# Two parts of the input in one 512-column matmul, halves added outside PSUM, in an FFN of fp32 split matmuls

## The chip, the cores and the metric

The kernel runs on one core of a Trainium2 chip. The metric is device time in microseconds for one execution, as the median over runs. TensorE (PE) does the matmuls, VectorE (DVE) and ScalarE (ACT) the elementwise work, GpSimd (POOL) and SyncE (SP) start DMAs; each engine runs its own instruction list and waits on semaphores.

## The reference

A sequence of 256 tokens of width 1024 goes through two layers of a first block (FFN, four kinds of attention merged by gates, FFN) and two layers of a second block (FFN, dilated attention or retention, FFN). All is fp32. There are eight FFNs; each is, after an RMS norm,

```python
def swiglu(x, w_gate, w_up, w_down):
    return (jax.nn.silu(x @ w_gate) * (x @ w_up)) @ w_down
```

with `w_gate`, `w_up` of 1024 x 2816 and `w_down` of 2816 x 1024. The result is added to the residual stream with a factor of 0.5 (in the second block after a norm of its own).

## The kernel before

**Split operands.** TensorE takes fp32r operands, which keep fewer bits than fp32. So each fp32 operand is split into a high part (a copy rounded to fp32r, made by ScalarE) and a low part (the operand less its high part, made by DVE). A product is then three matmuls into the same place in PSUM: high weights times high input, high weights times low input, low weights times high input. `uTh` and `uTl` are the two parts of the normed and transposed input, 128 partitions x 8 blocks `k` of 256 tokens each; `stationary_weights` issues the three matmuls for one block of 128 x 128 weights, with the weights as the stationary operand (loaded anew for each matmul) and 256 token columns moving.

**Weights.** All weights come as one stream of slots of 128 x 3072 floats, 1.5 MB each, through a ring of four buffers. SP loads slot c+4 when PE signals (`ring_used`) that slot c is done. For an FFN a slot holds, for 128 hidden columns, 1024 floats of gate weights, 1024 of up and 1024 of down. `high(c)` is one of two buffers for high parts, `low(c)` is written over the ring buffer itself.

**An FFN** works on 22 tiles of 128 hidden columns. PE's order is: gate and up of tile 0; a small matmul `root_row` that spreads the norm's scale over a row; four matmuls that zero the PSUM banks 0 to 3, in which the output of 256 x 1024 gathers over all tiles; then for each tile t gate and up of t+1, followed by down of t; at the end the last two downs. Gate and up of a tile are 2 parts x 8 blocks x 3 matmuls; both parts share one bank (4 or 5, by turns), 256 columns each. Down is 12 matmuls of 512 columns (L845).

DVE and ScalarE work through the tiles in order. For tile g: ScalarE takes the high part of the down weights of slot c (L1444) and DVE the low part (L1774). When gate and up are done (`gu_ready`), DVE scales both by the norm's row, out of PSUM into `gu` (L1779); ScalarE applies Silu to the gate (L1446); DVE multiplies with the up part (L1783); ScalarE takes the high part of the product (L1448) and DVE the low part (L1786), which signals `hidden_ready` for PE's down. Then ScalarE and DVE take the high and low part of the gate and up weights of slot c+2 (L1453 and L1791), and the latter signals `lo_ready` for PE's gate and up two tiles on. After the last tile DVE adds the output to the residual stream `h` (L1807; in the second block L1822 and L1828 with squares on ScalarE between), and the next stage's norm begins with transposes of `h` on PE (L810), whose PSUM banks in front of an FFN are 5, 6, 7 and 0.

In tile 0 the first eight blocks wait one by one for DVE's low part of the input (L1742), and DVE copies the scale row out of PSUM (L1764) ahead of the first scaling.

Of the kernel before, what the change touches and what calls it, by code (L numbers as in the profile page):

```python
# [10 lines left out]
F32R = mybir.dt.float32r  # L11
# [4 lines left out]
P = 128  # L16
# [150 lines left out]
def build(nc, stream, x_rows, norm_gT_2, gains_2, table_2, pick_2, ret_const, decay, norm_gT, mla_gT, sinks, posT, lam, subln, table_1, consts, flip_dram, pick_1, out):  # L167

    ctx = ExitStack()
    with ctx:  # L170
# [13 lines left out]
        xn = sb("xn", [P, TT, D])  # L184
        uTh = sb("uTh", [P, KD, SEQ], F32R)
        uTl = sb("uTl", [P, KD, SEQ], F32R)
        hid_hi = sb("hid_hi", [P, 2, SEQ], F32R)
# [52 lines left out]
        gu = work_all[:, 1024:2048].rearrange("p (n a c) -> p n a c", n=2, a=2)  # L240
        mT_2 = row[:, :, :].rearrange("p a b -> p (a b)")[:, 0:KD * SEQ].rearrange("p (k t) -> p k t", k=KD)
        flatY = yR[:, :, :, :].rearrange("p a b c -> p (a b c)")
        qR = flatY[:, 0:TT * 768].rearrange("p (t n) -> p t n", t=TT)
# [96 lines left out]
        uT_act_ready = sem("uT_act_ready")  # L340
        gu_ready = sem("gu_ready")
        silu_ready = sem("silu_ready")
        prod_ready = sem("prod_ready")
# [417 lines left out]
        def _(pe):  # L761
# [62 lines left out]
            def ffn(f, c0, p, last_of_all=False):  # L824

                def gate_up(c, t, i=None, first=False):
                    split_weights(c, i)
                    for part in range(2):
                        for k in range(KD):
                            if first and part == 0:  # L830
                                pe.wait_ge(uT_dve_ready, KD * p + k + 1)
                            last = stationary_weights(ps[:, 4 + t % 2, part * SEQ:(part + 1) * SEQ], c,
                                                      slice(part * D + k * P, part * D + (k + 1) * P), k,
                                                      k == 0, k == KD - 1)
                    last.then_inc(gu_ready, 1)
# [18 lines left out]
                gate_up(c0, 0, first=True)  # L854
                root_row(p, 7)
                for b in range(4):
                    pe.matmul(ps[:, b, :], zero_bf[:, :], zero_bf[:, 0:1].to_broadcast([1, 512]),
                              start=True, stop=False, skip_group_check=True)
# [338 lines left out]
            def dilated_pieces(c0, hp, ns, p):  # L1197
                for n in ns:
# [13 lines left out]
                    if hp == 0 and n == 3:  # L1212
                        pe.wait_ge(row_ready, 1)
                        for tt in range(TT):
# [186 lines left out]
        def _(act):  # L1401
# [31 lines left out]
            def ffn(f, c0):  # L1433
                def tile(g, i=None):
# [7 lines left out]
                    elif SPLIT_INDEX[c] >= 2:  # L1442
                        act.wait_ge(ring_used, emptied_before(c))
                    act.activation(high(c)[:, 2 * D:3 * D], ring[:, c % NS, 2 * D:3 * D], ACT.Copy).then_inc(down_hi, 1)  # L1444
                    act.wait_ge(gu_scaled, later(v))
                    act.activation(sil[:, g % 2, :], gu[:, g % 2, 0, :], ACT.Silu).then_inc(silu_ready, 1)  # L1446
# [266 lines left out]
        def _(dve):  # L1713
# [41 lines left out]
            def copy_row(p, bank, residues=False):  # L1755
# [3 lines left out]
                if residues:  # L1759
                    dve.tensor_copy(r_row[:, :].rearrange("p (r j) -> p j r", r=4),  # L1760
                                    src.rearrange("p (j r) -> p j r", r=4)).then_inc(row_ready, 1)
                    dve.wait_ge(row_ready, 1)
                else:
                    link(dve.tensor_copy(r_row[:, :], src))  # L1764

            def ffn(f, c0, p):
                def tile(g, i=None):
# [8 lines left out]
                    if i is None and g == 0:  # L1776
                        copy_row(p, 7)
                    dve.wait_ge(gu_ready, later(v))
                    dve.tensor_tensor(gu[:, g % 2, :, :], ps[:, 4 + g % 2, :].rearrange("p (a c) -> p a c", a=2),  # L1779
                                      r_row[:, :].rearrange("p (a c) -> p a c", a=1).to_broadcast([P, 2, SEQ]),  # L1780
# [795 lines left out]
```

## Time and profile before

| | us |
|---|---|
| median of 3 runs | 3060.45 (3059.64 to 3062.14) |
| the profiled execution | 3062.16 |
| its span, first to last instruction | 3060.4 |
| PE busy | 2904.5 (95%) |
| DVE busy | 1683.4 (55%) |
| ACT busy | 1222.1 (40%) |
| POOL busy | 88.2 (3%) |

The mean granted TensorE clock is 0.976 of full speed. DMA moves 488.50 MB, 160 GB/s on average. Matmuls overlap each other in the pipeline, so the time that one of them shows (288 ns for 256 columns) is longer than the distance between two starts; the starts are what counts. A row of the chain tells for each stretch of time which work the end of the program waited for.

### The profile page before, as it was taken

The numbers are of one execution on the slowest core, as the hardware profiler recorded it, in microseconds if no ns is written. First come the engines' busy times: TensorE is split into PE (matmuls) and PEld (weight loads), VectorE is DVE, ScalarE is ACT, GpSimd is POOL, SyncE is SP. The second block draws the span as 40 slices with busy tenths as digits, with TensorE's granted clock in tenths as the row PEclk, the third lists the DMA queues.
The fourth block names the chain that finished last, engine by engine and source line by source line (L and its number), as shares of the span: only waits on it lengthen the run. The fifth ranks groups of instructions, "written<-read, shape, count | busy, mean of one in ns | idle before, by whom it ended". The sixth has DMA issues, their size and how long they took to land.

```text
span 3060.4 us, 46670 instructions
## 1 busy us (share of the span) xinstructions
PE 2904.5 (95%) x19462; PEld 2616.1 (85%) x19462; DVE 1683.4 (55%) x2543; ACT 1222.1 (40%) x1725; POOL 88.2 (3%) x135
## 2 busy tenths in 40 slices
PE   7999799999999979999999999999999998997998
PEld 7988788799899878879989989996998998883798
DVE  5555466455655536636565554444556555552555
ACT  4443344244444434424444443323444443441443
POOL 1000000000000000000010001100000000000000
PEclk9999899999999989999999999999999999998999
DMA  6544233445455424346555544333454544431453
GB/s 234 186 177 160 109 126 143 159 158 184 170 186 185 174 104 145 125 159 222 185 169 184 186 164 136 132 132 116 169 185 163 184 185 152 161 145 62 156 186 125
DMA packets 49047, 488.50 MB, mean 160 GB/s; under 512 B 6480, under 2 KB 6576, under 8 KB 10520
## 3 DMA queue, kind: packets, MB, share of 16 engines
q1 hardware_dynamic: 43192, 470.44, 42.0%
q0 software_dynamic: 5728, 16.25, 1.8%
q8 instruction: 94, 1.54, 0.2%
q14 instruction: 33, 0.27, 0.0%
HBM read 485.47 MB, written 1.19 MB: 159 GB/s over the span
## 4 chain that ended last, share of the span: by engine, by line
PE 86%; DVE 7%; ACT 4%; issue 2%; DMA 1%; POOL 0%; DVEq 0%; ACTq 0%; SPq 0%; POOLq 0%
PE ps L794 64%; PE ps L845 14%; ACT ring_hi L1408 2%; DVE ring_lo L1725 2%; PE ps L810 1%; PE ps L1244 1%; PE ps L1053 1%; PE ps L1262 1%; DMA ring<-stream_dram 1%; PE ps L1252 1%; DMA norm_g<-norm_gT_dram 1%; DVE ring_lo L1791 1%; PE ps L1239 0%; PE ps L1159 0%; ACT ring_hi L1453 0%
## 5 line engine op out<-in xcount | busy, mean ns | idle before, releaser
L794 PE MATMUL ps<-uTh,ring_hi 128*128 128x256 f32 x4176 | 1202.3, 288 | 20.7 <-DVE qkT L1840 7.1
L794 PE MATMUL ps<-uTl,ring_hi 128*128 128x256 f32 x4176 | 1184.7, 284 | 0.0
L794 PE MATMUL ps<-uTh,ring_lo 128*128 128x256 f32 x4176 | 1184.2, 284 | 0.0
L794 PEld LDWEIGHTS ps<-uTh,ring_hi 128*128 128x128 f32 x4176 | 804.4, 193 | 48.2 <-issue 17.8
L794 PEld LDWEIGHTS ps<-uTl,ring_hi 128*128 128x128 f32 x4176 | 804.4, 193 | 7.6 <-issue 0.5
L794 PEld LDWEIGHTS ps<-uTh,ring_lo 128*128 128x128 f32 x4176 | 803.7, 192 | 0.0
L1791 DVE TENSOR_TENSOR ring_lo<-ring,ring_hi 128x2048 fp32r<-128x2048 f32 x174 | 399.0, 2293 | 242.7 <-ACT ring_hi L1453 242.7
L1725 DVE TENSOR_TENSOR ring_lo<-ring,ring_hi 128x3072 fp32r<-128x3072 f32 (+1 forms) x100 | 297.3, 2974 | 325.2 <-ACT ring_hi L1408 325.1
L1446 ACT ACTIVATE work_all<-work_all 128x256 f32<-128x256 f32 x176 | 73.6, 418 | 756.0 <-DVE work_all L1779 756.0
L1408 ACT ACTIVATE ring_hi<-ring 128x3072 fp32r<-128x3072 f32 (+1 forms) x100 | 245.4, 2454 | 300.6 <-DMA ring<-stream_dram 153.9
L1453 ACT ACTIVATE ring_hi<-ring 128x2048 fp32r<-128x2048 f32 x174 | 330.7, 1901 | 1.7 <-DMA ring<-stream_dram 1.5
L845 PE MATMUL ps<-ring_hi,hid_hi 128*128 128x512 f32 x704 | 277.0, 393 | 0.0
L845 PE MATMUL ps<-ring_lo,hid_hi 128*128 128x512 f32 x704 | 276.0, 392 | 0.0
L845 PE MATMUL ps<-ring_hi,hid_lo 128*128 128x512 f32 x704 | 273.9, 389 | 0.0
L1779 DVE TENSOR_TENSOR work_all<-ps,r_row 128x512 f32<-128x512 f32 x176 | 121.6, 691 | 183.6 <-PE ps L794 183.4
L1774 DVE TENSOR_TENSOR ring_lo<-ring,ring_hi 128x1024 fp32r<-128x1024 f32 x176 | 214.4, 1218 | 1.3 <-ACT ring_hi L1444 1.3
L794 PE MATMUL ps<-ring_hi,uTh 128*128 128x384 f32 (+1 forms) x512 | 174.0, 340 | 15.4 <-DVE ring_lo L1725 10.5
L1444 ACT ACTIVATE ring_hi<-ring 128x1024 fp32r<-128x1024 f32 x176 | 183.7, 1044 | 0.7 <-PE ps L845 0.7
L794 PE MATMUL ps<-ring_hi,uTl 128*128 128x384 f32 (+1 forms) x512 | 171.1, 334 | 0.0
L794 PE MATMUL ps<-ring_lo,uTh 128*128 128x384 f32 (+1 forms) x512 | 171.1, 334 | 0.0
L845 PEld LDWEIGHTS ps<-ring_hi,hid_lo 128*128 128x128 f32 x704 | 132.2, 188 | 28.9
L845 PEld LDWEIGHTS ps<-ring_hi,hid_hi 128*128 128x128 f32 x704 | 132.9, 189 | 25.2 <-DVE hid_lo L1786 2.2
(278 smaller groups left out, 2834.0 us busy)
## 6 DMA issues: line engine op xcount, KB each, us to landing
ring<-stream_dram SPq DMA_DIRECT2D x299, 1536.0 KB, 6.4
mlaT_all<-bias_vectors POOLq DMA_DIRECT2D x32, 96.0 KB, 2.9
bias<-gains_dram POOLq DMA_DIRECT2D x5, 512.0 KB, 7.6
yR<-bias_vectors POOLq DMA_DIRECT2D x1, 2048.0 KB, 10.5
mlaT_all<-bias_vectors POOLq DMA_DIRECT2D x32, 64.0 KB, 2.9
row<-ret_const_dram POOLq DMA_DIRECT2D x1, 1280.0 KB, 5.7
h<-x_rows_dram POOLq DMA_DIRECT2D x2, 512.0 KB, 11.8
yR<-gains_dram POOLq DMA_DIRECT2D x2, 512.0 KB, 9.8
```

What stands on the lines that cost most here:

```text
L794: m = pe.matmul(out_, lhsT, rhs, start=start, stop=stop, **kw)
L810: last = pe.transpose(ps[:, banks[kp], j * SEQ + tt * P:j * SEQ + tt * P + P], h[:, tt, k * P:(k + 1) * P], ident)
L845: last = pe.matmul(ps[:, tt * 2 + half, :], x, w[:, cols], start=False, stop=final and x is x_lo, skip_group_check=True)
L1053: last = pe.transpose(ps[:, 2 + j, b * P:(b + 1) * P], probs_sb[:, j, b * P:(b + 1) * P], ident)
L1408: act.activation(split_part(c, high(c)), split_part(c, ring[:, c % NS, :]), ACT.Copy)\
L1444: act.activation(high(c)[:, 2 * D:3 * D], ring[:, c % NS, 2 * D:3 * D], ACT.Copy).then_inc(down_hi, 1)
L1446: act.activation(sil[:, g % 2, :], gu[:, g % 2, 0, :], ACT.Silu).then_inc(silu_ready, 1)
L1453: act.activation(high(c)[:, 0:2 * D], ring[:, c % NS, 0:2 * D], ACT.Copy).then_inc(hi_ready, 1)
L1725: dve.tensor_tensor(split_part(c, ring_lo[:, c % NS, :]), split_part(c, ring[:, c % NS, :]), split_part(c, high(c).bitcast(F32)), ALU.subt ...
L1774: dve.tensor_tensor(ring_lo[:, c % NS, 2 * D:3 * D], ring[:, c % NS, 2 * D:3 * D], high(c)[:, 2 * D:3 * D].bitcast(F32), ALU.subtract)
L1779: dve.tensor_tensor(gu[:, g % 2, :, :], ps[:, 4 + g % 2, :].rearrange("p (a c) -> p a c", a=2), r_row[:, :].rearrange("p (a c) -> p a c", ...
L1791: dve.tensor_tensor(ring_lo[:, c % NS, 0:2 * D], ring[:, c % NS, 0:2 * D], high(c)[:, 0:2 * D].bitcast(F32), ALU.subtract).then_inc(lo_rea ...
```

## The change

For one part and one block k, the high weights now meet both parts of the input in a single matmul of 512 columns. For this `uTh` and `uTl` become the two halves of one tile `uT`, next to each other for each k. The first 256 columns of a bank gather high times high, the other 256 high times low; low weights times high input go to the first 256 as before. Gate and up then need a bank each, and two tiles are in work, so banks 4 to 7 are used. The halves are joined outside TensorE: ScalarE copies the second halves of both banks into `gu_low`, DVE adds them to the first halves into `gu`, waits for that on a semaphore, and then does the scaling from `gu`.

As bank 7 is no longer free, `root_row` goes through bank 3, and the zeroing matmul of that bank waits until DVE has copied the row (`row_ready`). That semaphore now counts over all stages, so other waits on it have new values.

```diff
-        uTh = sb("uTh", [P, KD, SEQ], F32R)
-        uTl = sb("uTl", [P, KD, SEQ], F32R)
+        uT = sb("uT", [P, KD, 2, SEQ], F32R)
+        uTh, uTl = uT[:, :, 0, :], uT[:, :, 1, :]
...
+        gu_low = work_all[:, 2048:2560].rearrange("p (a c) -> p a c", a=2)
...
-                            last = stationary_weights(ps[:, 4 + t % 2, part * SEQ:(part + 1) * SEQ], c,
-                                                      slice(part * D + k * P, part * D + (k + 1) * P), k,
-                                                      k == 0, k == KD - 1)
+
+                            cols, bank = slice(part * D + k * P, part * D + (k + 1) * P), ps[:, 4 + 2 * (t % 2) + part, :]
+                            mm(bank, high(c)[:, cols], uT[:, k, :, :].rearrange("p a t -> p (a t)"), k == 0, False,
+                               skip_group_check=True)
+                            last = mm(bank[:, 0:SEQ], low(c)[:, cols], uTh[:, k, :], False, k == KD - 1,
+                                      skip_group_check=True)
...
-                root_row(p, 7)
+                root_row(p, 3)
                 for b in range(4):
+                    if b == 3:
+                        pe.wait_ge(row_ready, p + 1)
                     pe.matmul(ps[:, b, :], zero_bf[:, :], zero_bf[:, 0:1].to_broadcast([1, 512]),
                               start=True, stop=False, skip_group_check=True)
...
-                        pe.wait_ge(row_ready, 1)
+                        pe.wait_ge(row_ready, p + 1)
...
+                    act.wait_ge(gu_ready, later(v))
+                    act.activation(gu_low, ps[:, 4 + 2 * (g % 2):6 + 2 * (g % 2), SEQ:2 * SEQ], ACT.Copy)\
+                        .then_inc(gu_halved, 1)
                     act.wait_ge(gu_scaled, later(v))
...
-                    dve.wait_ge(row_ready, 1)
                 else:
-                    link(dve.tensor_copy(r_row[:, :], src))
+                    dve.tensor_copy(r_row[:, :], src).then_inc(row_ready, 1)
+                dve.wait_ge(row_ready, p + 1)
...
-                        copy_row(p, 7)
-                    dve.wait_ge(gu_ready, later(v))
-                    dve.tensor_tensor(gu[:, g % 2, :, :], ps[:, 4 + g % 2, :].rearrange("p (a c) -> p a c", a=2),
+                        copy_row(p, 3)
+                    dve.wait_ge(gu_halved, later(v))
+                    dve.tensor_tensor(gu[:, g % 2, :, :], ps[:, 4 + 2 * (g % 2):6 + 2 * (g % 2), 0:SEQ],
+                                      gu_low, ALU.add).then_inc(gu_summed, 1)
+                    dve.wait_ge(gu_summed, later(v))
+                    dve.tensor_tensor(gu[:, g % 2, :, :], gu[:, g % 2, :, :],
                                       r_row[:, :].rearrange("p (a c) -> p a c", a=1).to_broadcast([P, 2, SEQ]),
                                       ALU.mult).then_inc(gu_scaled, 1)
```

## Rows read from the trace of the kernel before

**Rows 1.** The page, shares of the chain that ended last, by line

```profile
PE ps L794 64%; PE ps L845 14%; ACT ring_hi L1408 2%; DVE ring_lo L1725 2%; PE ps L810 1%; PE ps L1244 1%; PE ps L1053 1%; PE ps L1262 1%; DMA ring<-stream_dram 1%; PE ps L1252 1%; DMA norm_g<-norm_gT_dram 1%; DVE ring_lo L1791 1%; PE ps L1239 0%; PE ps L1159 0%; ACT ring_hi L1453 0%
```

**Rows 2.** The chain inside the first FFN: start us, us, engine and line

```profile
104.44 2.75 PE ps L845 x12
107.19 5.75 PE ps L794 x48
...
115.69 5.75 PE ps L794 x48
```

**Rows 3.** Window of eleven tiles: PE, PEld, DVE, ACT, POOL busy; clock, DMA, GB/s

```profile
104.48:197.98 93.50, 93.50 (x661) 88.10 (x660) 54.71 (x55) 39.51 (x44) 0.00 (x0) 1.00 0.51 185
```

**Rows 4.** Timeline of DVE, one tile: start, us; idle before and releaser in brackets

```profile
104.48 0.69 DVE L1779 TENSOR_TENSOR work_all<-ps,r_row 128x512 f32<-128x512 f32 x1 [1.18 <-PE ps L794]
...
110.59 1.22 DVE L1774 TENSOR_TENSOR ring_lo<-ring,ring_hi 128x1024 fp32r<-128x1024 f32 x1
112.98 0.69 DVE L1779 TENSOR_TENSOR work_all<-ps,r_row 128x512 f32<-128x512 f32 x1 [1.18 <-PE ps L794]
```

**Rows 5.** The chain at the end of the first FFN

```profile
206.48 0.70 DVE work_all L1779
...
208.54 1.92 ACT ring_hi L1453
...
210.49 2.29 DVE ring_lo L1791
212.78 1.81 DVE h L1807 x3
```

**Rows 6.** Timeline of PE, one tile: down, then gate and up

```profile
197.78 0.40 PE L845 MATMUL ps<-ring_hi,hid_hi 128*128 128x512 f32 x1
...
199.17 0.39 PE L845 MATMUL ps<-ring_hi,hid_hi 128*128 128x512 f32 x1
...
200.53 0.28 PE L794 MATMUL ps<-uTh,ring_hi 128*128 128x256 f32 x1
...
206.28 0.40 PE L845 MATMUL ps<-ring_hi,hid_hi 128*128 128x512 f32 x1
```

**Rows 7.** Timeline of PE, matmuls of 384 columns after the first FFN

```profile
218.05 0.34 PE L794 MATMUL ps<-ring_lo,uTh 128*128 128x384 f32 x1
...
226.03 0.34 PE L794 MATMUL ps<-ring_hi,uTl 128*128 128x384 f32 x1
```

**Rows 8.** Groups of ScalarE by shape: busy us, mean ns, idle before

```profile
L1624 ACT ACTIVATE work_all<-ps 128x384 f32<-128x384 f32 x72 | 32.3, 487 | 108.7 <-PE ps L1053 108.0
...
L1502 ACT ACTIVATE work_all<-ps,small 128x512 f32<-128x512 f32 x32 | 22.0, 688 | 124.5 <-DVE small L1858 124.5
...
L1554 ACT ACTIVATE yR<-ps 128x512 f32<-128x512 f32 x4 | 2.4, 597 | 5.6 <-PE ps L952 5.6
```

**Rows 9.** Timeline of DVE, start of the first FFN

```profile
29.56 0.42 DVE L1764 COPY r_row<-ps 128x256 f32<-128x256 f32 x1 [1.53 <-PE ps L821]
30.02 0.69 DVE L1779 TENSOR_TENSOR work_all<-ps,r_row 128x512 f32<-128x512 f32 x1
...
37.25 0.68 DVE L1779 TENSOR_TENSOR work_all<-ps,r_row 128x512 f32<-128x512 f32 x1
```

**Rows 10.** Who waited for L1786, hidden's low part: us, times

```profile
  PEld ps L845: 2.2, 8
```

**Rows 11.** The chain at the sixth FFN's end: last down but one, wide copy

```profile
2310.18 2.76 PE ps L845 x12
...
2321.35 1.93 ACT ring_hi L1453
```

**Rows 12.** Timeline of PE, zeroing at the start of the first FFN

```profile
29.45 1.04 PE L857 MATMUL ps<-zero_bf 1*128 1x512 bf16 x4
```

**Rows 13.** Timeline of ScalarE, start of the first FFN

```profile
26.25 1.28 ACT L1446 ACT_TABLE_LOAD   x1
```

**Rows 14.** What ended idle time ahead of L1453: us, times

```profile
  DMA ring<-stream_dram: 1.5, 3
```

More of the change, by code:

```diff
@@ L341, in build @@
         gu_ready = sem("gu_ready")
+        gu_halved = sem("gu_halved")
+        gu_summed = sem("gu_summed")
         silu_ready = sem("silu_ready")
```

## The prediction

> **What bounds the kernel now.** I began with the chain that ended last, on the page: 64% of the span in it is the matmul helper at L794 and 14% the down matmuls at L845 [rows 1]. L794 serves other stages too, so I went into the middle of one FFN. There the chain of work alternates 5.75 us of gate and up (48 matmuls) with 2.75 us of down (12 matmuls), and no other engine comes between [rows 2]; in eleven such tiles PE is busy 93.5 of 93.5 us, at a granted clock of 1.00, its 2.4 GHz level [rows 3]. The tile period is 8.50 us, and 176 tiles (8 FFNs of 22) make about half of the span. VectorE works through its own list once in that period and then idles 1.18 us, waiting for PE's gate and up [rows 4]. So in the middle of an FFN only PE's time counts; VectorE comes second, not far behind.
>
> At an FFN's end this turns round. The chain there goes from the last gate and up through the scaling on DVE, Silu, the product, the high part, ScalarE's 2048-wide copy, DVE's 2048-wide subtraction, and only then the add into h that starts the next stage [rows 5]. The tail is a DVE and ScalarE chain, eight times.
>
> **What PE gains.** For each of the 16 pairs of part and k in a tile, three loads with matmuls of 256 columns become one of 512 and one of 256. Columns stay the same (768); one load and one matmul go. The question is what a matmul costs beyond its columns. From the first gate-and-up matmul at 200.53 to the first down matmul at 206.28 are 48 steps: 0.1198 us each [rows 6]. At 2.4 GHz 256 columns take 0.1067, so 0.0131 is cost per load and matmul. The same comes out at 384 columns: 46 steps from 218.05 to 226.03 are 0.1735 each, 0.0135 over 0.160 [rows 7]. The 512-column form appears in the trace as down, with a new load for each matmul as in the new code. Its twelve steps from 197.78 to 200.53 are 0.2292 each; but the first six take 0.2317 and the last six 0.2267 [rows 6], and the last are 0.0133 over 0.2133, as at the other widths. I can't name what slows the first six. A pair now costs 3 x 0.1198 = 0.3594, afterwards 0.1198 + 0.2292 = 0.3490 or 0.1198 + 0.2267 = 0.3465: a gain of 0.0104 or 0.0129. I take the middle, 0.0117, and keep both ends.
>
> The count is 176 x 16 = 2816. In tile 0 of each FFN the first eight k wait one by one for DVE's low part of the input, so I count no gain there: 2816 - 64 = 2752. Gain 2752 x 0.0117 = **32.2 us** (28.6 to 35.5). The period becomes 8.50 - 16 x 0.0117 = 8.31.
>
> A rule of the Trainium skill speaks against the change ("TensorE: Matmul & The Clock Gate", section on the back-to-back issue gap): at full clock a matmul costs its columns over 2.4 GHz plus about 2.5 ns. By the rule one matmul less per pair gives 2752 x 0.0025 = 6.9 us, by the rows 32.2; the rows show 13 ns at three widths, and they decide.
>
> **What ScalarE and VectorE get.** Each tile adds a ScalarE copy of the low halves, 128x512 out of PSUM, and a DVE add of 128x512; the scaling now reads SBUF. The copy doesn't exist before. Nearest rows: a 128x512 plain copy out of PSUM at L1554 takes 0.597 us, one with an operand from `small` at L1502 0.688, one of 384 columns 0.487 [rows 8]. I take 0.60. The add has the form of today's scaling, 0.69 us from PSUM [rows 4]; the trace's 1024 and 2048 wide subtractions from SBUF, 1.22 and 2.29 us [rows 4, 5], lie on the same line per element, so the scaling itself stays at 0.69. DVE's wait for its own add: the copy of the row scale at 29.56 lasts 0.42 and the instruction waiting for it starts at 30.02 [rows 9], so about 0.04.
>
> Throughput first. Where DVE is late it shows its own loop: at the start of the FFN the scaling at 30.02 is followed by the next at 37.25 without a wait for PE, 7.23 us [rows 9]. Add and wait make it 7.23 + 0.73 = 7.96, against a period of 8.31: DVE still idles 0.35 us. ScalarE's new copy needs only the matmuls, and its busy time of 39.51 in 93.50 us [rows 3] becomes some 4.2 us of 8.31, so in DVE's loop it doesn't add. The first tiles start late by about 1.5 us and catch up 0.35 each.
>
> Latency next. Gate and up to hidden grows by 0.60 + 0.73 + 0.02 for the extra handover = **1.35 us** (1.18 to 1.44 with the ends above: the copy at 0.487 as for 384 columns and no handovers, or at 0.688 [rows 8]). In mid-FFN what waits for it has cover: hidden's high part is ready 2.06 us after the scaling starts [rows 5], its low part one short DVE instruction later, and down needs them only after the previous down (2.75) and the next gate and up (5.57). The low weights for the gate and up after next are ready at about 110.6, where DVE goes on to its next subtraction [rows 4], and PE gets to them at 115.69 [rows 2]; 5.1 us of cover, 3.7 left. Bank reuse hangs on the same signal. If that cover were gone, each microsecond would be paid in every tile.
>
> At the FFN's end there is no cover. PE already waits there for the low part of hidden, 2.2 us over the eight ends [rows 10], and the next stage starts after DVE's list [rows 5]: 1.35 goes onto the path each time. At the sixth FFN's end the chain passes through a weight load instead, and ScalarE's wide copy starts when that has landed, at 2321.35 [rows 11]. By the other ends it could have started at 2312.95 (the end of a down) + 5.75 + 2.08 (206.46 to 208.54) = 2320.8, so about 0.5 us is absorbed there. Loss 8 x 1.35 - 0.5 = **10.3 us** (8.9 to 11.0).
>
> **Smaller edits.** The row scale now passes through bank 3, and the fourth zeroing matmul waits for DVE's copy of it. Four zeroings run from 29.45 for 1.04 us [rows 12]; a 512-column matmul shows 0.39 to its end [rows 6], so they start 0.22 apart and the fourth at about 30.10; the copy is done at 29.98 [rows 9]. Behind this wait stand the fourth zeroing and gate and up of tile 1. I take 0.5 us over eight FFNs, with 0 to 2.4 as bounds (0.3 each if the queue restarts late). DVE would have held up nothing else: it was waiting for PE ahead of that copy. The Silu table load, 1.28 us [rows 13], falls behind the new copy if it is placed next to Silu: from about 29.5 to 30.8, and Silu can't start before 30.02 + 0.73 + 0.72 = 31.5. The new layout of uT keeps runs of 256 and of 128 contiguous; the counts at row_ready change values of waits that exist. Both: nothing. Weight loads: ScalarE waited 1.5 us in all for them at L1453 [rows 14], 2% more rate is asked for, and the copy comes 1.1 us later after down than now, so also nothing; bound 0 to 1.5.
>
> **Sum** on the profiled execution: 3062.16 - 32.2 + 10.3 + 0.5 = 3040.8. It stands 1.7 us above the median of the runs, 3060.45, so I predict **3039 us**. Its own range: gain 28.6 to 35.5, tail 8.9 to 11.0, zeroing 0 to 2.4, that is 15 to 27 net, 3034 to 3046.
>
> **Rivals.**
> - *DVE becomes the bound.* If add, wait and handovers make its loop longer than 8.31, it paces the FFN, and as the FFN ends on DVE's list the lag isn't forgiven: 21 periods x 8 = 168 times the excess. It turns the change slower where the loop passes 8.31 + 21/168 = 8.44, that is 0.48 above my 7.96. At 8.6 it would be about 3088. For it: the margin is only 0.35. Against: each duration has a row of the same size, and DVE's back-to-back loop is seen, not added up. Chance 0.09 (0.03 of it still faster, 0.01 same, 0.05 slower).
> - *A matmul less saves nothing.* The excess would belong to the columns, not to the instruction, and the long matmul would take 2 x 0.1198; the gain is 0 and the tail is paid: 3060.45 + 10.8 = 3071. For it: the first six of down, at 0.2317, go half of the way. Against: equal excess at 256, 384 and 512 columns in all other rows. Chance 0.06 (0.02 same, 0.04 slower). By the Trainium skill's 2.5 ns per matmul, in the section above, it would come to an estimated 3064.
> - *The tail is hidden anyway*: the next stage waits for something else, and the 10.3 isn't paid: 3029. Against: [rows 5]. Chance 0.05.
> - *The weight load is what paces 256 columns*, and 512 columns hide it whole: 0.2133 for the long one gives a gain of 0.0263 x 2752 = 72, so 2999. Against: down's 0.2267 with the same loads. Chance 0.04.
>
> **How the numbers follow.** Likeliest case 0.76. About 0.2% (6 us) is what a measurement of this kernel can tell from none. Faster 0.76 + 0.03 + 0.05 + 0.04 = 0.88, same 0.01 + 0.02 = 0.03, slower 0.05 + 0.04 = 0.09. The range 3027 to 3056 holds the likeliest case, the hidden tail and the mild end of a DVE bound; it leaves out the rest of that rival, the matmul that saves nothing and the load, together 0.16.
>
> **What would show it.** In mid-FFN a tile period of 8.29 to 8.33; two starts of a pair 0.347 to 0.349 apart; DVE idle before the add about 0.3 us, its releaser ScalarE's new copy. The copy near 0.60, the add 0.69. At an FFN's end PE idles about 1.6 us before the last down, and the last gate and up stands 1.35 us further from the first add into h. PE instructions fall by 2816. I am wrong if DVE never idles in mid-FFN, if a pair takes over 0.355, or if PE waits inside the loop for hidden or low weights.

## The result, and the profile after

The changed kernel takes 3051.0 us (median of 7 runs, 3049.47 to 3052.72), against 3060.45 for the kernel before in the same session (7 runs, 3059.07 to 3062.14). The ratio is 0.9968, with a 95% interval of 0.9957 to 0.9979: 9.45 us faster, where 21 were forecast. The profiled execution took 3051.32 us over a span of 3049.6.

The page first: its line of engines, and the group of ScalarE's new copy.

```profile
PE 2886.1 (95%) x16646; PEld 2465.3 (81%) x16646; DVE 1803.4 (59%) x2719; ACT 1326.3 (43%) x1901; POOL 88.5 (3%) x135
...
L1454 ACT ACTIVATE work_all<-ps 128x512 f32<-128x512 f32 x176 | 105.3, 598 | 375.0 <-PE ps L797 375.0
```

The matmuls went from 19462 to 16646, so the 2816 that were to go are gone, and the copy lasts 598 ns. The question is what the missing matmuls gave. Here is the chain of work, in the middle of the first FFN and at its end (start us, us, engine and line):

```profile
103.31 2.75 PE ps L851 x12
106.05 5.64 PE ps L797 x32
...
198.30 5.66 PE ps L797 x32
...
203.98 0.61 ACT work_all L1454
...
204.61 0.70 DVE work_all L1790
...
205.34 0.70 DVE work_all L1793
...
211.52 1.81 DVE h L1821 x3
```

Against [rows 2], gate and up went from 5.75 to 5.64 us. Down is unchanged at 2.75, so the period is 8.39 us, not 8.31. At the end, from the first instruction after the last gate and up (203.98) to the first add into h (211.52) are 7.54 us, against 212.78 - 206.48 = 6.30 in [rows 5]. That end is not typical: ScalarE's wide copy took 1.92 us there in the kernel before, and 1.82 at the second end. The second end, before and then after:

```profile
793.17 0.70 DVE work_all L1779
...
799.36 1.81 DVE h L1807 x3
```

```profile
788.17 0.61 ACT work_all L1454
...
795.70 1.81 DVE h L1821 x3
```

There it is 799.36 - 793.17 = 6.19 before and 795.70 - 788.17 = 7.53 after, so 1.34 us are lost.

The timeline of PE shows the new pairs one by one (start, us, operation, tiles, shape). A matmul's duration overlaps the next, so starts are to be compared.

```profile
97.50 0.39 PE L797 MATMUL ps<-uT,ring_hi 128*128 128x512 f32 x1
97.73 0.28 PE L797 MATMUL ps<-uT,ring_lo 128*128 128x256 f32 x1
97.84 0.40 PE L797 MATMUL ps<-uT,ring_hi 128*128 128x512 f32 x1
...
103.14 0.40 PE L851 MATMUL ps<-ring_hi,hid_hi 128*128 128x512 f32 x1
```

Sixteen pairs from 97.50 to 103.14 are 0.3525 us each. The distances between starts in the trace, in ns, settle into a rhythm over three pairs: 232, 118, 241, 120, 236, 113. The 512 columns cost 236 on average and the 256 columns 117, where 227 to 229 and 119.8 had gone into the sum.

DVE, in the middle of the first FFN (idle before and releaser in brackets):

```profile
103.97 0.69 DVE L1790 TENSOR_TENSOR work_all<-ps,work_all 128x512 f32<-128x512 f32 x1 [0.35 <-ACT work_all L1454]
104.70 0.69 DVE L1793 TENSOR_TENSOR work_all<-work_all,r_row 128x512 f32<-128x512 f32 x1
```

Add and scaling take 0.69 each, 0.04 apart, and DVE idles 0.35 us waiting for ScalarE's copy. DVE isn't the bound.

Two more places. First, who waited for DVE's low part of hidden (us, times); then the zeroing matmuls at the first FFN's start, from the timeline of PE.

```profile
  PEld ps L851: 13.1, 8
```

```profile
29.34 1.04 PE L865 MATMUL ps<-zero_bf 1*128 1x512 bf16 x4
30.31 0.50 PE L797 MATMUL ps<-uT,ring_hi 128*128 128x512 f32 x1
```

The wait of weight loads for hidden's low part grew from 2.2 [rows 10] to 13.1 us over the eight FFN ends, 1.36 each. The next gate and up starts 30.31 - 29.34 = 0.97 us after the first zeroing. The kernel before has the same 0.97 from the first zeroing to the next gate and up, and so it is at all eight FFN starts; the new wait for the row costs nothing.

**Where the 9.45 us came from.** In 21 of an FFN's 22 tiles gate and up is 0.11 us shorter, so the period falls from 8.500 to 8.387: 168 x 0.113 = 19.0 us gained. Tile 0 gains nothing: from the end of DVE's first low part of the input to the first zeroing it takes 7.29 us in the mean of eight, 7.26 before. For the ends, a measure that all share is the time from the first down matmul behind the last gate and up to DVE's first instruction of the next stage. It was 6.30 us at ends two to five and seven and is 7.65; at the eighth 4.49 and 5.84. So 1.24 at the first end, 1.35 at each of these six, and 0.7 at the sixth (below) make 10.0 lost. Net 9.0, against 9.45 measured (6 to 13 by the interval). By the starts of down matmuls, the stretches from the first down to the last down of each run of FFNs last 1455.5 us together before and 1446.5 after: 9.0 of the 10.8 us by which the two profiled executions differ.

### The profile page after: what moved, and what is told of

It reads as the page before. It is cut to its first block, busy times and chain, and to the rows that moved or that the text cites. A ratio compares the mean times of both kernels' runs of the same rounds, so it can differ in the third digit from the quotient of the medians.

```text
span 3049.6 us, 41390 instructions
## 1 busy us (share of the span) xinstructions
PE 2886.1 (95%) x16646; PEld 2465.3 (81%) x16646; DVE 1803.4 (59%) x2719; ACT 1326.3 (43%) x1901; POOL 88.5 (3%) x135
## 4 chain that ended last, share of the span: by engine, by line
PE 85%; DVE 7%; ACT 4%; issue 2%; DMA 1%; POOL 0%; DVEq 0%; ACTq 0%; SPq 0%; POOLq 0%
PE ps L797 64%; PE ps L851 14%; ACT ring_hi L1416 2%; DVE ring_lo L1736 2%; PE ps L1252 1%; PE ps L813 1%; PE ps L1061 1%; PE ps L1270 1%; PE ps L1260 1%; DMA norm_g<-norm_gT_dram 1%; DVE ring_lo L1805 1%; PE ps L1247 0%; PE ps L1167 0%; ACT ring_hi L1464 0%; DMA ring<-stream_dram 0%
## 5 line engine op out<-in xcount | busy, mean ns | idle before, releaser
L797 PE MATMUL ps<-uT,ring_hi 128*128 128x512 f32 (+1 forms) x5536 | 1523.8, 347 | 20.9 <-DVE qkT L1854 7.1
L797 PE MATMUL ps<-uT,ring_lo 128*128 128x256 f32 x4176 | 1179.3, 282 | 0.0
L797 PEld LDWEIGHTS ps<-uT,ring_hi 128*128 128x128 f32 x5536 | 963.7, 192 | 171.4 <-issue 16.9
L797 PEld LDWEIGHTS ps<-uT,ring_lo 128*128 128x128 f32 x4176 | 797.8, 191 | 6.2
L797 PE MATMUL ps<-ring_hi,uT 128*128 128x384 f32 (+1 forms) x1024 | 264.7, 338 | 15.3 <-DVE ring_lo L1736 10.0
L1454 ACT ACTIVATE work_all<-ps 128x512 f32<-128x512 f32 x176 | 105.3, 598 | 375.0 <-PE ps L797 375.0
L797 PEld LDWEIGHTS ps<-ring_hi,uT 128*128 128x128 f32 x1024 | 187.2, 192 | 17.8 <-DVE ring_lo L1736 11.5
L797 PE MATMUL ps<-ring_lo,uT 128*128 128x384 f32 (+1 forms) x512 | 171.5, 335 | 0.0
L851 PEld LDWEIGHTS ps<-ring_hi,hid_hi 128*128 128x128 f32 x704 | 132.1, 188 | 43.8 <-DVE hid_lo L1800 13.1
L1790 DVE TENSOR_TENSOR work_all<-ps,work_all 128x512 f32<-128x512 f32 x176 | 121.6, 691 | 51.5 <-ACT work_all L1454 50.8
L851 PEld LDWEIGHTS ps<-ring_lo,hid_hi 128*128 128x128 f32 x704 | 132.2, 188 | 21.0
```

Of the source, the lines that this page charges most:

```text
L797: m = pe.matmul(out_, lhsT, rhs, start=start, stop=stop, **kw)
L851: last = pe.matmul(ps[:, tt * 2 + half, :], x, w[:, cols], start=False, stop=final and x is x_lo, skip_group_check=True)
L1454: act.activation(gu_low, ps[:, 4 + 2 * (g % 2):6 + 2 * (g % 2), SEQ:2 * SEQ], ACT.Copy)\
L1790: dve.tensor_tensor(gu[:, g % 2, :, :], ps[:, 4 + 2 * (g % 2):6 + 2 * (g % 2), 0:SEQ], gu_low, ALU.add).then_inc(gu_summed, 1)
```

## Experiments

Medians of the kernel before in these sessions: 3061.7 us for e1 to e3 (14 runs), 3060.99 for e5 and e6 (9 runs).

**e1: three matmuls again, with all the new work of ScalarE and DVE.** It pays the tail and takes PE's gain away.

```diff
-mm(bank, high(c)[:, cols], uT[:, k, :, :].rearrange("p a t -> p (a t)"), k == 0, False,
-   skip_group_check=True)
+mm(bank[:, 0:SEQ], high(c)[:, cols], uTh[:, k, :], k == 0, False, skip_group_check=True)
+mm(bank[:, SEQ:2 * SEQ], high(c)[:, cols], uTl[:, k, :], False, False, skip_group_check=True)
```

> Everything of the change but its point: the halves have their own columns, banks and the ScalarE copy and DVE add, and bank 3 carries the row, but high weights times the two parts of the input stay two matmuls of 256 columns, as before. Theory (the tail is what the new elementwise work costs, mid-FFN is PE's): 48 starts 0.120 apart and an 8.50 us period as before, each FFN's end some 1.25 us later, 3070 us (3067 to 3073). Rival (new work or banks slow PE in mid-FFN, which is why a pair came out at 0.3525 and not 0.3477): starts over 0.120 apart here too, period over 8.50, 3080 us or more.

Measured: 3068.79 us (9 runs), ratio 1.0023 (1.0013 to 1.0033), slower by 7.1. Its chain, mid-FFN and at the first end:

```profile
107.37 5.75 PE ps L797 x48
...
206.66 0.61 ACT work_all L1454
...
214.20 1.81 DVE h L1821 x3
```

Gate and up is back at 5.75, to the digit what [rows 2] show, with the new ACT and DVE work beside it; the end is 7.54 as in the changed kernel. So the new work doesn't slow PE, and the tail alone costs 4 to 10 us by the interval. In the trace, the stretches from first to last down that lasted 1455.5 us before last 1466.3 here, 10.8 more. The missing part of the gain has to lie in the matmuls themselves.

**e2: the same matmuls, eight of 512 and then eight of 256 for each part.** Only the order differs.

```diff
                             mm(bank, high(c)[:, cols], uT[:, k, :, :].rearrange("p a t -> p (a t)"), k == 0, False,
                                skip_group_check=True)
+                        for k in range(KD):
+                            cols = slice(part * D + k * P, part * D + (k + 1) * P)
                             last = mm(bank[:, 0:SEQ], low(c)[:, cols], uTh[:, k, :], False, k == KD - 1,
                                       skip_group_check=True)
```

> The changed kernel with another order inside a part: the eight 512-column matmuls first, then the eight of 256 columns. Theory (alternating widths cost extra; in a run of one width a matmul costs its columns plus 13 ns): starts settle at 0.2267 and 0.120, gate and up takes about 5.55 to 5.60 us instead of 5.64, period 8.30 to 8.35, gain 7 to 16 us over the changed kernel: 3035 to 3044 us. Rival (the price belongs to the columns, whatever their order, or to work on the other engines): gate and up stays at 5.64, 3051 us within 3.

Measured: 3041.32 us (5 runs), ratio 0.9939 (0.9926 to 0.9953). From its chain and its timeline of PE (xN: so many matmuls in a row):

```profile
103.03 2.75 PE ps L853 x12
105.77 5.56 PE ps L797 x32
```

```profile
105.61 1.98 PE L797 MATMUL ps<-uT,ring_hi 128*128 128x512 f32 x8
107.42 1.11 PE L797 MATMUL ps<-uT,ring_lo 128*128 128x256 f32 x8
108.38 2.00 PE L797 MATMUL ps<-uT,ring_hi 128*128 128x512 f32 x8
110.22 1.12 PE L797 MATMUL ps<-uT,ring_lo 128*128 128x256 f32 x8
```

Gate and up is 5.56, so a pair is 0.3475, the forecast's middle. Same columns, same loads, same count: order alone is worth 0.08 us per tile. Over 168 tiles that is 13 us, of which 9.7 show in the medians; e5 says where part of it stays. The first eight, behind down's 512 columns, take 107.42 - 105.61 = 1.81 us; the second eight, behind 256 columns, 110.22 - 108.38 = 1.84. The distances between starts show why: the first five after a change from 256 to 512 columns take 233, 236, 228, 233 and 230 ns, and then 227. Over 227 each, that is some 27 ns, once per group.

**e3: the last tile of each FFN in the old form** (three matmuls into one bank, no copy, no add), everything else as changed.

```diff
+                    if c == c0 + FT - 1:
+                        for part in range(2):
+                            for k in range(KD):
+                                last = stationary_weights(ps[:, 6, part * SEQ:(part + 1) * SEQ], c,
+                                                          slice(part * D + k * P, part * D + (k + 1) * P), k,
+                                                          k == 0, k == KD - 1)
+                    else:
...
+                    if g < FT - 1:
+                        dve.wait_ge(gu_halved, later(v - f))
...
+                    else:
+                        dve.wait_ge(gu_ready, v)
+                        src = ps[:, 6, :].rearrange("p (a c) -> p a c", a=2)
```

> The changed kernel with the last tile of each FFN in the old form: three matmuls of 256 columns into one bank, no ScalarE copy and no add, scaling straight from PSUM. Theory (the longer chain at each FFN's end costs 1.25 us, eight times): the last gate and up to the first add into h shrinks to 6.3 us as before, PE's wait before the last down falls from 1.2 to 0.3 us, minus 10 us plus 8 x 0.11 for the slower last tile: 3042 us (3039 to 3045). Rival (the ends are not on the path, the loss sits elsewhere): 3051 us within 3.

Measured: 3040.95 us (5 runs), ratio 0.9934 (0.9921 to 0.9948). The group of down's weight loads (busy us, mean ns, then idle before and what ended most of it):

```profile
L858 PEld LDWEIGHTS ps<-ring_hi,hid_hi 128*128 128x128 f32 x704 | 132.2, 188 | 33.2 <-DVE hid_lo L1813 2.8
```

The wait for hidden's low part falls from 13.1 to 2.8 us over the eight ends, near the 2.2 of [rows 10]. From the first down matmul behind the last gate and up to DVE's first instruction of the next stage it takes 6.39 us at seven ends, against 7.65 in the changed kernel. The time falls by 10 us, about what the tail had cost. With e1 this shows the tail from both sides.

**e4: TensorE alone**, one stretch of matmuls after another, each with its own pattern of widths; the rest of the computation is left out. This program and e7 to e9 ran once each, so what counts in them is how steadily a pattern repeats within its stretch. Three of the stretches:

```diff
+            for n in range(96):
+                pe.matmul(ps[:, 1, 0:SEQ], (hi, hi, lo)[n % 3][:, W[n // 3 % 16]], narrow(n // 3), **go(n, 95))
+            for n in range(N):
+                pe.matmul(ps[:, 2, :], hi[:, W[n % 16]], wide(n), **go(n, N - 1))
+            for n in range(N):
+                pe.matmul(ps[:, 3, :], hi[:, W[n % 16]], wide(n), start=n == 0, stop=False, skip_group_check=True)
+                pe.matmul(ps[:, 3, 0:SEQ], lo[:, W[n % 16]], narrow(n), start=False, stop=n == N - 1, skip_group_check=True)
...
```

> The disputed cost by itself: PE alone, no DMA and no work on ScalarE or DVE while it runs; everything else of the computation is left out. Stretches, each load anew: 256 columns; 256 with high, high, low weights; 512; 512 and 256 by turns; eight and eight; by turns with the second input from another tile and into another bank; by turns with 64 weight columns; 384; by turns with a zero input; 512 and 384 by turns. Theory (alternating widths cost, inside PE): 0.120, 0.120, 0.2267, a pair of 0.353 by turns, 0.347 for eight and eight, 0.1735 for 384. Rival 1 (other engines' memory traffic slows it): a pair of 0.347 by turns as well. Rival 2 (the price belongs to the columns): 256 at 0.120, 512 near 0.24 in every order. If the weight load is what hurts behind a short matmul, 64 weight columns bring the pair to 0.347 or below; if two streams meet in one memory tile or bank, the other tile and bank do; if the array's load of data does, the zero input does.

The first matmul of six of the ten stretches, from the timeline of PE:

```profile
51.86 0.39 PE L238 MATMUL ps<-uT,hi 128*128 128x512 f32 x1
...
63.15 0.40 PE L242 MATMUL ps<-uT,hi 128*128 128x512 f32 x1
...
85.66 0.39 PE L249 MATMUL ps<-uT,hi 128*64 128x512 f32 x1
...
96.54 0.34 PE L252 MATMUL ps<-uT,hi 128*128 128x384 f32 x1
...
107.63 0.39 PE L254 MATMUL ps<-uZ,hi 128*128 128x512 f32 x1
...
118.73 0.39 PE L257 MATMUL ps<-uT,hi 128*128 128x512 f32 x1
```

The granted clock is 1.00 from 33.06 to 118.73, the 2.4 GHz level. By turns, 32 pairs take 63.15 - 51.86 = 11.29 us, 353 ns each, as in the kernel, with no other engine at work: the loss arises without them. The other stretches, per pair: 353 with a bank and a tile for each width, so neither sharing one matters; 350 in groups of eight; 347 by turns where all input is zero (118.73 - 107.63 = 11.10), which I had not expected; and 340 where only 64 weight columns are loaded each time (96.54 - 85.66 = 10.88; 227 and 113 ns). Matmuls of one width alone take 120 ns at 256 columns, also with two high and one low part as weights, 173.4 at 384 and, after the first five, 227 at 512. In the last stretch 512 and 384 columns by turns take 413 a pair (237 and 176), where the widths alone would make 400.

So the load has a part in it: half the weight columns make the 256-column matmul 113 ns instead of 120. And something chose between 353 and 347.

**e5: all sixteen matmuls of 512 columns, then all sixteen of 256.**

```diff
                             mm(bank, high(c)[:, cols], uT[:, k, :, :].rearrange("p a t -> p (a t)"), k == 0, False,
                                skip_group_check=True)
+                    for part in range(2):
+                        bank = ps[:, 4 + 2 * (t % 2) + part, :]
+                        for k in range(KD):
+                            cols = slice(part * D + k * P, part * D + (k + 1) * P)
                             last = mm(bank[:, 0:SEQ], low(c)[:, cols], uTh[:, k, :], False, k == KD - 1,
                                       skip_group_check=True)
```

> The changed kernel with all sixteen 512-column matmuls of a tile first, then all sixteen of 256. In the grouped run every change from 256 to 512 columns was followed by five long starts (233, 236, 228, 233, 230 ns instead of 227), two such changes in a tile. Theory (the changes of width cost, some 20 ns each net): one change less per tile, gate and up 5.54 instead of 5.56 us, 176 x 0.02 = 3.5 us less than grouped: 3038 us (3035 to 3041). Rival (how the runs are cut makes no difference once they are runs): 3041 us.

Measured: 3037.66 us (5 runs), ratio 0.992 (0.9907 to 0.9934). Its chain:

```profile
105.27 5.54 PE ps L797 x32
```

One change of width less, and 5.54 us: 16 x (0.2267 + 0.1198) = 5.544. This kernel has the price that the forecast's upper gain used.

The time shows less of it than the tiles. 168 tiles x 0.10 would be 16.8 us against the changed kernel, and 13.3 came. Part of it is lost in tile 0, where DVE makes the low parts of the input one by one, some 0.4 us apart. The first eight matmuls of 512 columns, one behind the other, need them faster than that: PE and its weight loads wait for them 26 times in the tiles 0 of four FFNs, 5.5 us in all, against twice and 0.5 us in the changed kernel. From the end of the first low part to the first zeroing, tile 0 takes 7.64 us in the mean of eight instead of 7.29, 2.8 us in all. Tile 0 in pairs and the other tiles in groups was not run.

**e6: e5 and e3 together**, the fastest version.

```diff
+                    if c == c0 + FT - 1:
+                        for part in range(2):
+                            for k in range(KD):
+                                last = stationary_weights(ps[:, 6, part * SEQ:(part + 1) * SEQ], c,
...
+                    else:
+                        for part in range(2):
+                            bank = ps[:, 4 + 2 * (t % 2) + part, :]
+                            for k in range(KD):
...
+                        for part in range(2):
+                            bank = ps[:, 4 + 2 * (t % 2) + part, :]
+                            for k in range(KD):
```

> Sixteen and sixteen, and the last tile of each FFN in the old form of three matmuls of 256 columns without copy and add. If the two costs are apart from each other, the gains add up: 3051 - 13 (order) - 10 (ends) = 3028 us (3025 to 3032). Rival (with a shorter gate and up the last tile's list on DVE stands behind that of the tile before it, as the run with the old last tile began to show, and part of the gain at the ends is lost): 3031 to 3035 us.

Measured: 3030.52 us (4 runs, 3027.31 to 3034.62), ratio 0.9901 (0.9886 to 0.9917): 30 us faster than before. It lies between the two expectations: the ends gave 7.1 us more than e5, not 10, but the runs spread over 7 us, so the times don't decide. DVE at the first FFN's end:

```profile
199.74 2.29 DVE L1822 TENSOR_TENSOR ring_lo<-ring,ring_hi 128x2048 fp32r<-128x2048 f32 x1 [1.38 <-ACT ring_hi L1476]
201.95 1.22 DVE L1797 TENSOR_TENSOR ring_lo<-ring,ring_hi 128x1024 fp32r<-128x1024 f32 x1
203.08 0.69 DVE L1810 TENSOR_TENSOR work_all<-ps,r_row 128x512 f32<-128x512 f32 x1
...
209.17 2.48 DVE L1838 SCALAR_TENSOR_TENSOR h<-ps,h 128x512 f32<-128x512 f32 x4
```

The last scaling (203.08) comes without idle time behind the two subtractions of the tile before: DVE's own list, not PE, is now what the end waits for. It is so in e3 too, and it costs little: from the first down matmul behind the last gate and up to the next stage, both kernels take 6.38 to 6.39 us at seven ends, 0.08 to 0.09 over the 6.30 of the kernel before. So the trace speaks against the rival: e6 loses no more at the ends than e3. The sum of the gains left out that the old form of the last tile takes 0.21 us longer than e5's (8.50 and 8.29 with down): 8 x 0.21 = 1.7. The stretches from first to last down fall from 1431.9 in e5 to 1422.8, by 9.1 us.

**e7: TensorE alone, with other loads and inputs.** The stretches by turns that the text speaks of are, in order: one input for all, zeros, the same weights, runs of 2, 4 and 16, 64 weight columns for the long matmul alone, and for the short one alone.

```diff
+            for n in range(64):
+                pe.matmul(ps[0:64, 1, 0:SEQ], hi[:, n % 16 * P:n % 16 * P + 64], narrow(n), **go(n, 63))
...
+            for what, n, o in turns("Wn"):
+                pe.matmul(ps[0:64, 5, :] if what == "W" else ps[:, 6, 0:SEQ], hi[:, o:o + 64] if what == "W" else lo[:, o:o + P], wide(n) if what == "W" else narrow(n), start=n == 0, stop=n == N - 1, skip_group_check=True)
...
```

> PE alone once more; everything else of the computation is left out. With 64 weight columns a pair by turns took 340 ns (227 and 113) instead of 353, so the load is in it. Stretches: 256; 256 with 64 weight columns; 384 with 64; by turns with the same input columns every time; by turns with zeros from eight places; by turns with the same weight columns every time; runs of two, four and sixteen; by turns with 64 weight columns for the long matmul alone, and for the short one alone. Theory A (columns cost 1/16 over their number, 113, 170 and 227 ns, and a 128-column load costs on top wherever a short matmul can't hide it): 113 for 256 and 170 for 384 with 64 columns; by turns the pair falls to 340 if the load behind the short matmul, that of the long one's weights, is halved, and stays near 353 if the other one is. Theory B (a fixed 13 ns per matmul, and changes of width cost): 120 for 256 and 173 for 384 with 64 columns too, and both halves matter. Runs: a pair near 353 by twos, 350 by fours, 347 by sixteen in both. Data against places: if zeros from eight places give 347 like the zeros before and the same input columns give 353, it is the data; the other way round, it is the place.

The chain, one piece for each pattern: 64 matmuls or 32 pairs. The four shown are 256 columns with 64 weight columns, 384 columns with 64 weight columns, and by turns with 64 weight columns for the long matmul alone, and for the short one alone.

```profile
34.43 7.26 PE ps L245 x64
41.69 11.09 PE ps L247 x64
...
119.58 10.89 PE ps L261 x64
130.47 11.11 PE ps L263 x64
```

With 64 weight columns, 256 columns take 113.4 ns (7.26 / 64). By turns, halving the load of the long matmul gives 340 per pair (227 and 113), of the short one 347, which full loads give as well (e4, and below). The long matmul's weights are loaded while the short one streams, and it is the short one's step that shrinks, with its own load whole: it is the long one's load that isn't hidden. Missed: at 384 columns 64 weight columns change nothing (173.3; 170 was expected), so the load isn't all of the excess; and by turns with one input for all, zeros or the same weights all came out at 347, which left open whether the data set it. In runs of two a pair took 349, not 353; in runs of four 351 and of sixteen 348, about as expected.

**e8: TensorE alone, six stretches by turns with other data:** as in e4; the same input values in eight places; a copy of the input; zero weights; the same weight values in sixteen places; the high part for both matmuls.

```diff
+            for n in range(N):
+                pe.matmul(ps[:, 3, :], hi[:, W[n % 16]], uSame[:, n % KD, :], start=n == 0, stop=False, skip_group_check=True)
+                pe.matmul(ps[:, 3, 0:SEQ], lo[:, W[n % 16]], uSame[:, n % KD, 0:SEQ], start=False, stop=n == N - 1, skip_group_check=True)
...
```

> PE alone, 512 and 256 columns by turns with 128 weight columns in every stretch; everything else of the computation is left out. Open is why a pair takes 353 ns when both operands move on, but 347 with zeros from eight places, with the same input columns or with the same weight columns every time. Stretches: as in the changed kernel; the same values in eight places as input; the varied input from another tile; zero weights from sixteen places; the same weight values in sixteen places; high weights for both matmuls. Theory data (what the array is fed decides): 353, 347, 353, 347, 347, 353. Rival place (where in memory the two streams stand to each other decides): 353 in all that step through both operands, whatever the values, except where another tile shifts the two against each other.

The first matmul of the first two stretches, from the timeline of PE:

```profile
44.02 0.40 PE L244 MATMUL ps<-uT,hi 128*128 128x512 f32 x1
...
55.33 0.40 PE L247 MATMUL ps<-uSame,hi 128*128 128x512 f32 x1
```

The first takes 55.33 - 44.02 = 11.31 us, 353 ns a pair, and so does each of the other five, zero weights and equal values included. The theory that data decides falls, for all values tried. What the stretches at 347 in e4 and e7 shared was what ran ahead of them: matmuls of 384 columns, or a stretch that was already at 347.

**e9: TensorE alone, the same stretch by turns behind six different runs:** 48 matmuls of 256 columns; 16 of 384; 16 of 512; one of 384; 16 of 256; 16 of 384.

```diff
+            for n in range(1):
+                pe.matmul(ps[:, 0, 0:384], hi[:, W[n % 16]], wide(n)[:, 0:384], **go(n, 0))
+            for n in range(N):
+                pe.matmul(ps[:, 2, :], hi[:, W[n % 16]], wide(n), start=n == 0, stop=False, skip_group_check=True)
+                pe.matmul(ps[:, 2, 0:SEQ], lo[:, W[n % 16]], narrow(n), start=False, stop=n == N - 1, skip_group_check=True)
...
```

> PE alone; everything else of the computation is left out. In the last run every stretch by turns took 353 ns a pair, with zeros and with equal values too: what the array is fed is not it. In the two runs before, the stretches with 347 were those that came behind a run of 384 columns. So by turns may have two steady rhythms, and which one it takes depends on what it is entered from. Here the same stretch by turns stands behind 48 of 256, 16 of 384, 16 of 512, a single 384, 16 of 256 and 16 of 384 columns. Theory (entry sets the rhythm): 353 behind 256 and 512, 347 behind sixteen of 384, both times; the single one decides nothing beforehand. Rival (chance of the memory layout of the earlier runs): 353 in all six.

From the timeline of PE, the first matmul of each of the first, second and fourth stretch by turns, and of what follows it:

```profile
30.99 0.40 PE L234 MATMUL ps<-uT,hi 128*128 128x512 f32 x1
...
42.30 0.34 PE L237 MATMUL ps<-uT,hi 128*128 128x384 f32 x1
...
45.11 0.39 PE L239 MATMUL ps<-uT,hi 128*128 128x512 f32 x1
...
56.20 0.39 PE L242 MATMUL ps<-uT,hi 128*128 128x512 f32 x1
...
71.16 0.34 PE L247 MATMUL ps<-uT,hi 128*128 128x384 f32 x1
71.34 0.39 PE L249 MATMUL ps<-uT,hi 128*128 128x512 f32 x1
...
82.44 0.28 PE L252 MATMUL ps<-uT,hi 128*128 128x256 f32 x1
```

Behind 256 columns 42.30 - 30.99 = 11.31 us; behind 384 columns 56.20 - 45.11 = 11.09; behind a single matmul of 384, 82.44 - 71.34 = 11.10. Behind 512 columns it is 11.29, and the repeats behind 16 of 256 and 16 of 384 come out as the first ones, at 353 and 347. One and the same instruction stream has two rhythms, and what ran ahead of it chooses one, which then holds for all 32 pairs. In the kernel, down's 512 columns stand ahead, and it runs at the slower one. In tile 0 of an FFN, which no down stands ahead of, both occur in the changed kernel: 230 and 117 in the first and second FFN, the slower one in the sixth and seventh. Whether a matmul of 384 columns ahead of each gate and up would bring the faster rhythm to the kernel was not run.

## Why the prediction was right in direction and wrong in size

**The step that failed** is the price of a pair: "afterwards 0.1198 + 0.2292 = 0.3490 or 0.1198 + 0.2267 = 0.3465". It measured 0.3525, beyond both ends. That makes the gain 0.0069 per pair, not 0.0117: 19.0 us where 32.2 (28.6 to 35.5) stood. Both prices came from runs of one width, and there they hold: e5 gives 5.54 us, the sum of the two. By turns they need not add up (e4: 353 ns with nothing else running). The row that told of it was in the working: the first six down matmuls at 0.2317 and the last six at 0.2267 [rows 6]. I wrote that I couldn't name what slows the first six, and took the middle. They stand behind 256 columns; e2 shows the same after each change of width. A price that differs between the start and the rest of a run says that what ran before matters. But the change of width by itself is not the whole cause: behind 384 columns the same turns take 347, the sum of the two prices (e9). The kernel runs in the slower of two rhythms, and no row of the kernel before showed the two widths by turns.

**The range.** 3051 lies outside the sum's own range of 3034 to 3046. It lies within 3027 to 3056 only because that was widened for a hidden tail and a mild DVE bound, and neither happened; that part is luck. No two errors cancelled: nearly all of the miss is the price of a pair. Of the signs named, the tile period (8.39) and the pair missed. DVE's idle time, the copy, the add and the count held, and so did the ends: PE's weight loads wait 13.1 / 8 = 1.64 us before the last down.

**The rivals.** "A matmul less saves nothing" held in part: of the forecast gain 59% came. But the excess does not belong to the columns; in groups the gain comes back. The others didn't happen: DVE idles 0.35 us, the tail isn't hidden, and no 512-column matmul took 213 ns. The line that a pair "over 0.355" would prove me wrong wasn't reached; it stood too far out, as at 0.3525 the tail already took more than half of the gain.

The Trainium skill ("TensorE: Matmul & The Clock Gate", "Back-to-back issue gap") puts a warm matmul at its columns over 2.4 GHz plus about 2.5 ns. It calls that the isolated gap, and says that in a stream of loads and matmuls both set the spacing. For matmuls with a full load of their own the rows show 13 ns over the columns at 256, 384 and 512 (e4); there the measurement decides. The rule's 6.9 us was too low a gain as the rows' 32.2 was too high.

**The tail**: 1.35 forecast for an end, 1.34 measured at the second (7.53 - 6.19), as much to 0.01 at five others, and 1.24 at the first (7.54 - 6.30). Copy and add are as priced, 0.63 and 0.73 from start to start. At the first end ScalarE's wide copy behind them came out at 1.81 instead of 1.92 [rows 5], which hides 0.1 of the loss there. At the sixth end, gate and up ends at 2312.95 + 5.75 = 2318.70 before [rows 2, 11], and the next stage starts on DVE 6.90 us later; in the changed kernel that is 7.56 (2309.37 to 2316.93), and the weight load is off the chain. So 0.66 was lost there, close to the 0.85 that 1.35 - 0.5 makes. Together 10.0, where 10.3 was forecast.

**DVE's loop**: 7.96 us forecast, and measured at the first FFN's start, in the timeline of DVE:

```profile
29.90 0.69 DVE L1790 TENSOR_TENSOR work_all<-ps,work_all 128x512 f32<-128x512 f32 x1
...
37.86 0.68 DVE L1790 TENSOR_TENSOR work_all<-ps,work_all 128x512 f32<-128x512 f32 x1
```

37.86 - 29.90 = 7.96. It idles 0.35 us in a period of 8.39, where 8.39 - 7.96 = 0.43 would be left by starts: back to back, an instruction starts some 0.09 before the one ahead has ended (e6: 201.95 + 1.22 against 203.08). The copy (598 ns for 0.60), the add (0.69) and the wait between them (0.04) are as priced. **Zeroing** cost nothing, where 0.5 was taken out of 0 to 2.4.

## What to carry to other kernels

Price a new instruction stream by a row with the same neighbours, not by a row with the same shape alone, or run that stream by itself first; where a run's first instructions are slower than its rest, ask what ran ahead before taking a mean. Merging matmuls by width pays most if each width then runs in a group: order alone was worth some 13 us here (e5 against the change). And where extra latency per tile is covered everywhere but at a stage's end, the last tile can keep its old form (e3: some 10 us).

## What the hardware showed that I had not expected

- The same stream of 512 and 256 columns by turns has two steady rhythms, 353 ns a pair (232, 118, 241, 120, 236, 113) and 347 (230, 117), and what ran before it sets which. A single matmul of 384 columns ahead of it was enough for the faster one (e9). None of the input and weight values tried changed it (e8).
- A group of 512 columns behind a group of 256 pays some 27 ns over its first five matmuls (e2).
- A load of 128 weight columns behind a 256-column matmul isn't quite hidden: 120 ns against 113 with 64 weight columns (e7). Behind 512 columns it is: 227 either way (e4).
- In the settled stretches of e4 and e7 to e9, mean steps are multiples of 6.67 ns: 113.3, 120, 173.3, 226.7, 346.7 and 353.3 are 17, 18, 26, 34, 52 and 53 of them.

What stays open is why 512 columns take 227 ns and not the 213 that 2.4 GHz would give, and how the entry sets the rhythm. The runs show that the loss needs no other engine (e4), that loads have a part in a pair's price (e7) and that none of the values tried has (e8); no run shows the mechanism.
